# Gated DeltaNet in an encoder step: two heads per transposition, scales folded into the decay factors, the first inverse made on GpSimd

## The chip, the cores and the metric

One core of a Trainium2 chip runs the whole step in one launch. The core has TensorE (PE: matrix products, into PSUM), VectorE (DVE), ScalarE (ACT), GpSimd (POOL, which cannot read PSUM) and SyncE (SP, which issues transfers here). Each runs its own instructions in order and waits on semaphores for the others. The metric is the device time of one execution in microseconds (us).

## What is computed

One layer of a streaming encoder over 1024 prompt tokens and 8 x 16 decode tokens: RMS norm, one input projection, chunk-band softmax attention and a gated DeltaNet side by side, gates, projections, and an MLP. Only the DeltaNet is touched. Cut to what matters, with L = 64 tokens to a chunk, 4 heads, dk = dv = 128:

```
q, k = l2_normalize(q), l2_normalize(k);  q = q * dk ** -0.5
gc = cumsum(g);  decay[i, j] = exp(gc[i] - gc[j]) for j <= i, else 0
a_mat = where(strict, beta[:, None] * (k @ k.T) * decay, 0) + eye(L)
u, w = solve(a_mat, [v * beta, k * beta * exp(gc)])        # unit lower triangular
qk = (q @ k.T) * decay;  q_dec = q * exp(gc);  k_dec = k * exp(gc[-1] - gc)
for each chunk in order:                                    # the scan over the state s
    v_new = u - w @ s
    o = q_dec @ s + qk @ v_new
    s = s * exp(gc[-1]) + k_dec.T @ v_new
```

## The kernel before, in words

The program runs in stages: norm and input projection, attention, the delta stage (`stage_delta`, L1098), and a long tail (projections, gates, MLP). The projection's outputs lie in DRAM (`proj`). The convolved q, k and v of the delta stage come back as `C` (`d_c`; two buffers, `C[0]` loaded during attention, L739).

The delta stage has 18 chunks, two of decode tokens (n = 0, 1) and 16 of the prompt, in **groups** of four, `GROUPS` (L1105): 0 to 3, 4 to 7, 8 to 11, 12 to 15 and 16, 17. The text calls them the first to the fifth (last) group. For each chunk, two pairs of heads at a time, the kernel goes through `steps(n)` (L1114):

- `pair`: TensorE makes k k^T and k q^T; DVE multiplies them by the decay factors `E` into `KQ` (L1579); POOL multiplies by the masks of the first two block levels into `M` (L1390).
- `turn`: TensorE turns k and v so that tokens lie on partitions (L1738), one head in each half of the partitions; ACT scales v into `U0` (L1478); DVE makes `kbe` and `kd` (L1591, L1592). POOL scales an identity into `S0` (L1407).
- `x0`: TensorE multiplies the first mask block by `S0` (L1744), DVE forms the first inverse from it (L1599) into `DD`.
- `x0t`: TensorE transposes it (L1749), ACT copies (L1483). POOL makes the other mask blocks and `QK` (L1394, L1400).
- levels 1 to 5 (`1a`, `1b` and so on): TensorE (L1760), ACT copy (L1495), TensorE (L1768), DVE subtraction (L1611). The inverse doubles its block size.
- `solve`: TensorE gives w and u, and ACT copies them (L1493).

`E`, `KQ` and the masks thus hold the decay alone; the factor beta / |k|^2 (`s_`, `negs`) goes in at `x0` and through `S0`.

Once per group come `decay` (exponents of `E`; POOL L1373, TensorE, ACT L1457), `sums` (squares of q and k on POOL, L1364; on ACT in the first group, L1462; their sums on TensorE, L1711; a copy to `rows` on DVE, L1563) and `cols` (the sums as columns, TensorE L1717; a root on ACT, L1467; small steps on DVE, L1567 to L1571).

The scan over the state goes on beside the steps of the group after: each prompt chunk has `read` (TensorE L1793 and L1797; POOL makes the decayed state `Sd`, L1414; DVE `v_new`, L1621; ACT L1503), `write` (TensorE L1804; DVE adds `Sd` into the state, L1625) and `out` (TensorE L1809; DVE L1630; squares on ACT, L1515). The two decode chunks instead go through `heads` in the first two groups: `mask` (POOL copies w and q into masked tiles, L1422 and L1426), `read` (TensorE L1823; POOL scales the eight states, L1432), `out`, `spread` and `write`. `fin` ends a group's output: `mean` (a root on ACT, L1525), `norm` (DVE L1670), and the turns (TensorE L1850, DVE L1678).

**What sets the order**: one list, `SCHED` (L1171). `schedule` runs through `STEPS` for each group, takes a step for all its chunks, and then what `between(g)` puts behind that step: `scan_places` puts read, write and out of the i-th scan chunk behind steps 2i, 2i + 1 and 2i + 2 of `STEPS`; `finals` stand behind 3b, 4b, 5a and 5b; `decay` behind 2b, `sums` of the next group behind `solve` and its `cols` behind `pair`. Every engine walks this list and does its own share in that order. The loads of `C` are issued by SP (`conv`, L1311), one per group, once the scan has read the buffer's last chunk.

## Time and profile before

| | |
|---|---|
| runs shown | 2028.17, 2032.09, 2030.87 us; median 2030.87 |
| the profiled execution | 2024.21 us, span 2022.5 us, mean granted clock 0.989 |
| busy in the span | PE 1940.6 us (96%), DVE 751.6 (37%), ACT 630.9 (31%), POOL 590.4 (29%) |
| delta stage | from about 782 to 998 us |

Times of rows are us from the start of the span. A row of the timeline has start, duration, engine, line, operation, tiles (out<-in), shape and number of instructions merged into it; in brackets stands how long the engine sat idle before it and what ended that. fp32 products appear as two records each. A row of windows has the busy time of each engine in a stretch, the granted clock of TensorE as a share of 2.4 GHz, the mean busy share of the 16 DMA engines and GB/s.

### The profile page before, as it was taken

Reading aid. Unit: us, or ns where it says so; the run is one execution under the profiler, and the core shown is the slowest. Engines: PE = TensorE matmul, PEld = TensorE weight load, DVE = VectorE, ACT = ScalarE, POOL = GpSimd, SP = SyncE. Lnnn points to the kernel's source line nnn. Section 1 sums busy time; section 2 is a strip of 40 time slices with the busy share of each in tenths; the row PEclk is TensorE's granted clock in tenths of the full one; section 3 lists DMA queues with packets and bytes.
Section 4 is the critical chain, followed back from the end, with each engine's and each line's share of the span. In section 5 each row is a group of like instructions: output and inputs, shape, how many; then the busy total and the mean of one; then the engine's idle time right before and its main releaser. Section 6 shows DMA issues by size and latency. Waiting matters only on the chain. (4 is left out here: it accounts for less than half of the span.)

```text
span 2022.5 us, 34281 instructions
## 1 busy us (share of the span) xinstructions
PE 1940.6 (96%) x14050; PEld 1763.3 (87%) x14050; DVE 751.6 (37%) x1498; ACT 630.9 (31%) x1267; POOL 590.4 (29%) x456
## 2 busy tenths in 40 slices
PE   7999999999998888899799999999999999999998
PEld 7899999999985666678699879999999999999997
DVE  5111777111125664555653191222222222222225
ACT  5101222100015664344443245222222222222222
POOL 3111111111122002644264144333333333333333
PEclk9999999999998998999899999999999999999999
DMA  4322223522227313121253232111111111111114
GB/s 119 108 90 88 76 88 113 216 88 88 88 76 241 112 64 85 60 81 39 64 166 106 94 136 84 42 42 42 42 42 42 42 42 42 43 42 42 42 62 168
DMA packets 159275, 169.22 MB, mean 84 GB/s; under 512 B 14188, under 2 KB 130044, under 8 KB 159151
## 3 DMA queue, kind: packets, MB, share of 16 engines
q1 hardware_dynamic: 152814, 141.52, 22.4%
q10 hardware_dynamic: 6336, 25.96, 3.2%
q8 instruction: 89, 1.46, 0.3%
q14 instruction: 36, 0.29, 0.0%
HBM read 126.84 MB, written 40.55 MB: 83 GB/s over the span
## 5 line engine op out<-in xcount | busy, mean ns | idle before, releaser
L2398 DVE TENSOR_TENSOR t_acc<-t_acc,t_B 128x512 f32<-128x512 f32 x252 | 173.2, 687 | 538.6 <-PE t_B L2504 538.6
L116 PE MATMUL i_ps<-x_hi,i_w_lo 128*128 128x384 f32 x1008 | 337.5, 335 | 0.0
L116 PE MATMUL i_ps<-x_lo,i_w_hi 128*128 128x384 f32 x1008 | 337.4, 335 | 0.0
L116 PE MATMUL i_ps<-x_hi,i_w_hi 128*128 128x384 f32 x1008 | 337.3, 335 | 0.0
L2491 PE MATMUL t_B<-t_merged_hi,t_wm_lo 128*128 128x384 f32 x768 | 256.9, 335 | 1.0 <-POOL t_wm_lo L2081 1.0
L2491 PE MATMUL t_B<-t_merged_hi,t_wm_hi 128*128 128x384 f32 x768 | 256.6, 334 | 0.0
L2491 PE MATMUL t_B<-t_merged_lo,t_wm_hi 128*128 128x384 f32 x768 | 256.6, 334 | 0.0
L106 POOL TENSOR_TENSOR i_w_lo<-i_w_raw,i_w_hi 128x1024 fp32r<-128x1024 f32 x44 | 105.4, 2396 | 433.5 <-ACT i_w_hi L101 433.5
L2081 POOL TENSOR_TENSOR t_wm_lo<-t_raw,t_wm_hi 128x1024 fp32r<-128x1024 f32 x49 | 118.7, 2422 | 296.0 <-ACT t_wm_hi L2156 296.0
L116 PEld LDWEIGHTS i_ps<-x_lo,i_w_hi 128*128 128x128 f32 x1008 | 189.8, 188 | 0.0
L116 PEld LDWEIGHTS i_ps<-x_hi,i_w_hi 128*128 128x128 f32 x1008 | 189.7, 188 | 0.0
L116 PEld LDWEIGHTS i_ps<-x_hi,i_w_lo 128*128 128x128 f32 x1008 | 189.6, 188 | 0.0
L2115 POOL TENSOR_TENSOR t_f_lo<-t_f,t_f_hi 128x384 fp32r<-128x384 f32 x96 | 97.4, 1015 | 212.6 <-ACT t_f_hi L2259 212.6
L101 ACT ACTIVATE i_w_hi<-i_w_raw 128x1024 fp32r<-128x1024 f32 x44 | 46.7, 1061 | 349.2 <-PE i_ps L116 324.4
L2156 ACT ACTIVATE t_wm_hi<-t_raw 128x1024 fp32r<-128x1024 f32 x49 | 51.4, 1051 | 316.5 <-PE t_B L2504 314.6
L482 DVE COPY i_out<-i_ps 128x384 f32<-128x384 f32 x78 | 43.5, 557 | 278.6 <-PE i_ps L116 278.6
L2491 PEld LDWEIGHTS t_B<-t_merged_hi,t_wm_lo 128*128 128x128 f32 x768 | 144.2, 188 | 1.8 <-POOL t_wm_lo L2081 1.3
L2491 PEld LDWEIGHTS t_B<-t_merged_lo,t_wm_hi 128*128 128x128 f32 x768 | 144.2, 188 | 0.6
L2491 PEld LDWEIGHTS t_B<-t_merged_hi,t_wm_hi 128*128 128x128 f32 x768 | 144.2, 188 | 0.0
L2504 PE MATMUL t_B<-t_wm_hi,t_f_lo 128*128 128x512 f32 x306 | 121.2, 396 | 0.0
L2504 PE MATMUL t_B<-t_wm_hi,t_f_hi 128*128 128x512 f32 x306 | 120.1, 393 | 0.0
L2504 PE MATMUL t_B<-t_wm_lo,t_f_hi 128*128 128x512 f32 x306 | 120.0, 392 | 0.0
(355 smaller groups left out, 3471.0 us busy)
## 6 DMA issues: line engine op xcount, KB each, us to landing
proj<-i_out ACTq DMA_DIRECT2D x44, 576.0 KB, 2.8
i_w_raw<-in_w_in SPq DMA_DIRECT2D x44, 512.0 KB, 3.7
t_raw<-in_w_up SPq DMA_DIRECT2D x32, 512.0 KB, 4.1
t_raw<-in_w_down SPq DMA_DIRECT2D x32, 512.0 KB, 3.5
t_gates<-proj SPq DMA_DIRECT2D x48, 192.0 KB, 2.5
a_k_cache<-in_cache_attn_k SPq DMA_DIRECT2D x8, 1024.0 KB, 7.7
a_v_cache<-in_cache_attn_v SPq DMA_DIRECT2D x8, 1024.0 KB, 5.3
d_c<-proj SPq DMA_DIRECT2D x3, 1536.0 KB, 7.1
```

The costliest lines, as they stand in the source:

```text
L101: act.activation(w.hi[s][:, :, :], w.raw[s][:, :, :], ACT.Copy).then_inc(w.hi_made, 1)
L106: pool.tensor_tensor(w.lo[s][:, :, :], w.raw[s][:, :, :], w.hi[s][:, :, :].bitcast(F32), ALU.subtract).then_inc(w.lo_made, 1)
L116: last = pe.matmul(out, a[s][:, c, :], b[:, c, tokens], start=k == 0, stop=k == n - 1)
L482: dve.tensor_copy(st[s][:, g * TG:(g + 1) * TG], ps[3 * s + g][:, 0:TG]).then_inc(free, 1)
L2081: pool.tensor_tensor(flat(lo), flat(raw[n % 2]), flat(h).bitcast(F32), ALU.subtract).then_inc(lo_made, 1)
L2115: pool.tensor_tensor(f_lo[j % 2][a][:, group(g)], f[e % 2][:, :], f_hi[j % 2][a][:, group(g)].bitcast(F32), ALU.subtract).then_inc(f_lo_ma ...
L2156: act.activation(flat(made_in(key)[0]), flat(raw[n % 2]), ACT.Copy).then_inc(hi_made, 1)
L2398: dve.tensor_tensor(a, a, B[(ND * j + d) % 4][:, :], ALU.add).then_inc(added, 1)
L2491: last = pe.matmul(B[5 + e % 3][:, 0:TG], p_[:, cc, :], q_[:, cc, group(g)], start=n == 0, stop=n == 3 * DC - 1)
L2504: done = pe.matmul(B[(ND * min(i, NP_ - 2) + d) % 4][:, :], p_[:, tile(t)], q_[:, cols], start=first and n == 0, stop=last and n == 5)
```

## The change

- `C` is laid out by chunk, so that two heads of one chunk lie side by side: each `conv` load becomes one transfer per chunk with rows of 64 tokens (256 bytes). The loads of `C[0]` become four.
- `turn`: one transposition of 128 x 128 turns two heads, four per chunk where eight products stood.
- `cols` gets a POOL part: `E` is multiplied by `s_`. `kd` takes the product `ers = er * s_`. `S0`, `negs` and the step `x0` go. In `pair`, POOL also makes the first inverse as identity minus the first mask block, into `DD[:, 1]`; `x0t` transposes from there into `DD[:, 0]`.
- `sums` and `cols` of the next group move to the steps 4b and 5b (3a and 3b in the first group); without `x0`, the scan's places move by one step.

Core of the diff:

```diff
     def steps(n):
-        return (["pair", "turn", "x0", "x0t"] + [f"{j}{x}" for j in range(1, levels(n)) for x in "ab"]
+        return (["pair", "turn", "x0t"] + [f"{j}{x}" for j in range(1, levels(n)) for x in "ab"]
                 + (["solve"] if n % 2 else []))
...
         if g:
-            out["pair"].insert(0, ("grp", g, "cols"))
...
         if g + 1 < NG:
             out["2b"].append(("grp", g + 1, "decay"))
-            out["solve"].append(("grp", g + 1, "sums"))
+            out["4b" if g else "3a"].insert(0, ("grp", g + 1, "sums"))
+            out["5b" if g else "3b"].append(("grp", g + 1, "cols"))
...
             def conv(g):
-                ts = first_token(GROUPS[g][0])
-                w = L * len(GROUPS[g])
-                sp.dma_start(C[g % 2][:, :, 0:w], env.proj[3 * AW:3 * AW + CONV, ts:ts + w].rearrange(
-                    "(c p) t -> p c t", p=P)).then_inc(c_in[g % 2], 16)
+                for n in GROUPS[g]:
+                    ts = first_token(n)
+                    sp.dma_start(C[g % 2][:, slot(n), :, :], env.proj[3 * AW:3 * AW + CONV, ts:ts + L].rearrange(
+                        "(c p) t -> p c t", p=P)).then_inc(c_in[g % 2], 16)
...
+                if kind == "grp" and s == "cols":
+                    m = GROUPS[n]
+                    wait(pool, "act", "grp", n, "decay")
+                    wait(pool, "dve", *item)
+                    e = E[n % 2][:, 0:len(m), :, :]
+                    did("pool", pool.tensor_tensor(e, e, bc(s_[:, m[0]:m[-1] + 1, :], 3, L), ALU.mult), item)
+                    continue
...
-                    ins = pool.tensor_tensor(M[k][:, 0:2, :, :], bc(K, 1, 2), bc(env.levc[:, 0:2, :], 2, 2), ALU.mult)
+                    pool.tensor_tensor(M[k][:, 0:2, :, :], bc(K, 1, 2), bc(env.levc[:, 0:2, :], 2, 2), ALU.mult
+                                       ).then_inc(first_blocks, 1)
+                    if n >= 4:
+                        wait(pool, "pe", "prep", solved(n - 4), "solve")
+                    pool.wait_ge(first_blocks, n + 1)
+                    ins = pool.tensor_tensor(DD[k][:, 1, :, :], bc(env.identc[:, :], 1, 2), M[k][:, 0, :, :], ALU.subtract)
...
                     for cc in range(2):
-                        src = C[0][:, 0:HB, L * cc:L * cc + L].rearrange("p h (f r t) -> p h f r t", f=2, r=2)
-                        for r in range(2):
-                            ins = pool.tensor_copy(Qm[:, :, cc, r, :, TS * r:TS * r + TS], src[:, :, :, r, :])
+                        for h in range(HB):
+                            src = head_c(cc, h).rearrange("p (f r t) -> p f r t", f=2, r=2)
+                            for r in range(2):
+                                ins = pool.tensor_copy(Qm[:, h, cc, r, :, TS * r:TS * r + TS], src[:, :, r, :])
...
                     if s == "pair":
-                        wait(dve, "act", "grp", n // 4, "decay")
+                        wait(dve, "pool", "grp", n // 4, "cols")
...
-                            for x, p in XP:
+                            for p in range(2):
                                 a = (2 * i + p) * P
-                                ins = pe.matmul(b[half(x), a:a + P], Cn[:, 4 + 4 * i + 2 * p + x, tok(n)], env.ident[:, :],
-                                                start=True, stop=True)
+                                ins = pe.transpose(b[:, a:a + P], Cn[:, k, 4 + 4 * i + 2 * p:6 + 4 * i + 2 * p, :].rearrange("p x t -> p (x t)"),
+                                                   env.ident[:, :])
```

The order of the instructions. First POOL in the third group, from the decayed state (`d_state_decayed`) of the scan's first chunk on. Before:

```order
L1414 TENSOR_TENSOR d_state_decayed<-d_state,d_g_last 128x512
L1407 TENSOR_TENSOR d_s<-identc,d_vec 128x128 x4
L1414 TENSOR_TENSOR d_state_decayed<-d_state,d_g_last 128x512
L1394 TENSOR_TENSOR d_m<-d_kq,levc 128x512
L1400 TENSOR_TENSOR d_qk<-d_kq,cumc 128x128
L1394 TENSOR_TENSOR d_m<-d_kq,levc 128x512
L1400 TENSOR_TENSOR d_qk<-d_kq,cumc 128x128
L1394 TENSOR_TENSOR d_m<-d_kq,levc 128x512
L1400 TENSOR_TENSOR d_qk<-d_kq,cumc 128x128
L1394 TENSOR_TENSOR d_m<-d_kq,levc 128x512
L1400 TENSOR_TENSOR d_qk<-d_kq,cumc 128x128
L1414 TENSOR_TENSOR d_state_decayed<-d_state,d_g_last 128x512 x2
```

With the change, from the last chunk's mask block (`d_m`) and first inverse (`d_dd`) of `pair` on:

```order
L1403 TENSOR_TENSOR d_m<-d_kq,levc 128x256
L1408 TENSOR_TENSOR d_dd<-identc,d_m 128x128
L1426 TENSOR_TENSOR d_state_decayed<-d_state,d_g_last 128x512
L1412 TENSOR_TENSOR d_m<-d_kq,levc 128x512
L1418 TENSOR_TENSOR d_qk<-d_kq,cumc 128x128
L1412 TENSOR_TENSOR d_m<-d_kq,levc 128x512
L1418 TENSOR_TENSOR d_qk<-d_kq,cumc 128x128
L1412 TENSOR_TENSOR d_m<-d_kq,levc 128x512
L1418 TENSOR_TENSOR d_qk<-d_kq,cumc 128x128
L1412 TENSOR_TENSOR d_m<-d_kq,levc 128x512
L1418 TENSOR_TENSOR d_qk<-d_kq,cumc 128x128
L1426 TENSOR_TENSOR d_state_decayed<-d_state,d_g_last 128x512 x3
```

The second chunk's decayed state stood ahead of the eight mask products and now stands behind them.

Next DVE in the fourth group, from the scan's last state sum (`d_state`) to the group's end: `d_dd` are the subtractions of levels 3, 4 and 5, `d_o` the output sum, and later the norm. Before:

```order
L1625 TENSOR_TENSOR d_state<-d_state_decayed,d_B 128x256 x2
L1630 TENSOR_TENSOR d_o_4851<-d_t_4855,d_B 128x256
L1611 TENSOR_TENSOR d_dd<-d_dd,d_B 128x256 x4
L1665 SCALAR_TENSOR_TENSOR d_vec<-d_vec 128x8
L1611 TENSOR_TENSOR d_dd<-d_dd,d_B 128x256 x4
L1669 RECIPROCAL d_vec<-d_vec 128x8
L1670 TENSOR_TENSOR d_o_4851<-d_o_4851,d_vec 128x1024
L1678 SCALAR_TENSOR_TENSOR oa_ob<-d_B,dgain,d_z 128x4x64 x2
L1611 TENSOR_TENSOR d_dd<-d_dd,d_B 128x128 x4
L1678 SCALAR_TENSOR_TENSOR oa_ob<-d_B,dgain,d_z 128x4x64 x2
```

With the change:

```order
L1631 TENSOR_TENSOR d_state<-d_state_decayed,d_B 128x256 x2
L1617 TENSOR_TENSOR d_dd<-d_dd,d_B 128x256 x4
L1636 TENSOR_TENSOR d_o_4853<-d_t_4857,d_B 128x256
L1671 SCALAR_TENSOR_TENSOR d_vec<-d_vec 128x8
L1617 TENSOR_TENSOR d_dd<-d_dd,d_B 128x256 x4
L1578 COPY d_rows<-d_B 128x128
L1675 RECIPROCAL d_vec<-d_vec 128x8
L1676 TENSOR_TENSOR d_o_4853<-d_o_4853,d_vec 128x1024
L1684 SCALAR_TENSOR_TENSOR oa_ob<-d_B,dgain,d_z 128x4x64 x2
L1617 TENSOR_TENSOR d_dd<-d_dd,d_B 128x128 x4
L1684 SCALAR_TENSOR_TENSOR oa_ob<-d_B,dgain,d_z 128x4x64 x2
```

The output sum has passed behind the subtractions of 3b, right ahead of the mean, and the copy of the next group's sums stands ahead of the norm.

Last POOL in the first group, behind the exponents' products (`d_g_cum`) of the second. Before:

```order
L1373 TENSOR_TENSOR d_g_cum<-cumc,g 128x512
L1422 COPY d_w_masked<-d_wu 128x4x2x16 x4
L1426 COPY d_q_masked<-d_c_53 128x4x2x16 x4
L1432 TENSOR_TENSOR d_states<-d_states,d_g_last 128x1024 x4
L1364 TENSOR_TENSOR d_sq_4853<-d_c_4850 128x1024
L1364 TENSOR_TENSOR d_sq_4854<-d_c_4850 128x1024
```

With the change:

```order
L1386 TENSOR_TENSOR d_g_cum<-cumc,g 128x512
L1369 TENSOR_TENSOR d_sq_4855<-d_c_4852 128x1024
L1369 TENSOR_TENSOR d_sq_4856<-d_c_4852 128x1024
L1377 TENSOR_TENSOR d_decay<-d_decay,d_vec 128x512
L1434 COPY d_w_masked<-d_wu 128x4x2x16 x4
L1439 COPY d_q_masked<-d_c_53 128x2x16 x16
L1445 TENSOR_TENSOR d_states<-d_states,d_g_last 128x1024 x4
```

Squares and the new product stand ahead of the masks, and the copies of q are sixteen.

## Rows read from the trace of the kernel before

**Rows 1.** Windows of the first and the third group.

```profile
core 0: us, PE busy (x) PEld busy (x) DVE busy (x) ACT busy (x) POOL busy (x), PEclk, DMA share, GB/s
791.20:833.67 42.47, 35.22 (x751) 29.89 (x749) 19.11 (x50) 15.04 (x48) 24.87 (x31) 0.95 0.17 44
...
872.89:915.87 42.98, 39.58 (x847) 33.89 (x843) 25.15 (x69) 19.68 (x67) 19.64 (x23) 1.00 0.17 52
```

**Rows 2.** Groups of POOL's instructions, 835 to 970 us: busy us, mean ns of one.

```profile
L1414 POOL TENSOR_TENSOR d_state_decayed<-d_state,d_g_last 128x512 f32<-128x512 f32 x13 | 13.5, 1040 | 10.6 <-DVE d_state L1625 10.6
...
L1407 POOL TENSOR_TENSOR d_s<-identc,d_vec 128x128 f32<-128x128 f32 x14 | 5.7, 435 | 0.2
```

**Rows 3.** Timeline and group rows of TensorE's steps turn, x0 and output turn.

```profile
876.03 3.66 PE L1738 MATMUL d_B<-ident,d_c 128*64 128x128 f32 x64
...
880.26 1.44 PE L1744 MATMUL d_B<-d_s,d_m 64*64 64x64 f32 x32
...
949.00 0.63 PE L1850 MATMUL d_B<-ident,d_o 128*128 128x128 f32 x4 [1.01 <-DVE d_o L1670]
...
L1850 PE MATMUL d_B<-ident,d_o 128*128 128x128 f32 x24 | 3.8, 283 | 2.7 <-DVE d_o L1670 2.7
```

**Rows 4.** Timeline, front of the third group.

```profile
874.10 2.79 POOL L1390 TENSOR_TENSOR d_m<-d_kq,levc 128x256 f32<-128x256 f32 x4 [13.76 <-DVE d_kq L1579]
...
882.94 1.28 POOL L1394 TENSOR_TENSOR d_m<-d_kq,levc 128x512 f32<-128x512 f32 x1
...
886.21 0.75 DVE L1625 TENSOR_TENSOR d_state<-d_state_decayed,d_B 128x256 f32<-128x256 f32 x2 [1.30 <-PE d_B L1804]
...
887.61 0.66 PE L1793 MATMUL d_B<-d_state,d_wu 128*64 128x128 f32 x8
...
889.51 1.06 POOL L1414 TENSOR_TENSOR d_state_decayed<-d_state,d_g_last 128x512 f32<-128x512 f32 x1
...
891.45 1.15 PE L1760 MATMUL d_B<-d_dd,d_m 64*64 64x64 f32 x32
```

**Rows 5.** Timeline: level 3b of the second group; mean chain of the fourth.

```profile
857.38 0.40 PE L1768 MATMUL d_B<-d_x,d_dd 64*64 64x64 f32 x8
...
942.04 0.42 DVE L1630 TENSOR_TENSOR d_o<-d_t,d_B 128x256 f32<-128x256 f32 x1 [1.40 <-PE d_B L1809]
...
943.21 1.28 ACT L1525 ACT_TABLE_LOAD   x1
...
944.62 0.76 ACT L1495 ACTIVATE d_x<-d_B 128x128 f32<-128x128 f32 x4
```

**Rows 6.** Timeline of TensorE, end of the fourth group: 5a, solve, sums.

```profile
946.85 1.14 PE L1760 MATMUL d_B<-d_dd,d_m 64*64 64x64 f32 x32
...
951.29 0.66 PE L1778 MATMUL d_B<-d_dd,d_kbe 64*128 64x64 f32 x8
...
956.00 0.64 PE L1711 MATMUL d_B<-d_sq,pick 128*32 128x128 f32 x16
```

**Rows 7.** Timeline of POOL in the first group: q's masks, the states.

```profile
816.05 1.00 POOL L1426 COPY d_q_masked<-d_c 128x128 f32<-128x128 f32 x4
...
820.92 7.97 POOL L1432 TENSOR_TENSOR d_states<-d_states,d_g_last 128x1024 f32<-128x1024 f32 x4 [3.87 <-PE d_B L1823]
```

**Rows 8.** Windows while 1 KB, 512-byte and 4-byte rows landed; POOL's waits (timeline).

```profile
895.00:901.00 6.00, 6.00 (x153) 5.05 (x150) 3.69 (x10) 3.59 (x11) 0.00 (x0) 1.00 0.84 261
938.00:942.00 4.00, 4.00 (x98) 3.48 (x96) 2.29 (x6) 2.53 (x6) 0.00 (x0) 1.00 0.72 199
19.00:23.50 4.50, 3.66 (x31) 3.27 (x29) 3.55 (x8) 4.43 (x10) 3.75 (x3) 1.00 1.38 47
...
856.59 3.75 POOL L1364 TENSOR_TENSOR d_sq<-d_c 128x1024 f32<-128x1024 f32 x2 [6.99 <-DMA d_c<-proj]
...
902.90 3.75 POOL L1364 TENSOR_TENSOR d_sq<-d_c 128x1024 f32<-128x1024 f32 x2 [8.46 <-DMA d_c<-proj]
```

**Rows 9.** Windows of the stage's start and of an idle stretch of TensorE.

```profile
785.30:795.50 10.20, 7.93 (x76) 5.71 (x75) 2.82 (x10) 4.08 (x6) 2.54 (x5) 0.50 1.14 314
828.60:831.30 2.70, 0.00 (x0) 0.00 (x0) 2.30 (x3) 2.37 (x3) 2.70 (x3) 1.00 0.00 0
```

More of the change, by code:

```diff
@@ L1114, in steps @@
     def steps(n):
-        return (["pair", "turn", "x0", "x0t"] + [f"{j}{x}" for j in range(1, levels(n)) for x in "ab"]
+        return (["pair", "turn", "x0t"] + [f"{j}{x}" for j in range(1, levels(n)) for x in "ab"]
                 + (["solve"] if n % 2 else []))
-    STEPS = ["pair", "turn", "x0", "x0t"] + [f"{j}{x}" for j in range(1, len(LEVELS)) for x in "ab"] + ["solve"]
+    STEPS = ["pair", "turn", "x0t"] + [f"{j}{x}" for j in range(1, len(LEVELS)) for x in "ab"] + ["solve"]
     def scan_places(g):
@@ L1175, in has @@
         if kind == "grp":
-            return {"decay": ("pool", "pe", "act"), "sums": ("pool" if n else "act", "pe", "dve"), "cols": ("pe", "act", "dve")}[s].count(eng)
+            return {"decay": ("pool", "pe", "act"), "sums": ("pool" if n else "act", "pe", "dve"), "cols": ("pe", "act", "dve", "pool")}[s].count(eng)
         if kind == "prep":
-            return {"pair": ("pe", "dve", "pool"), "turn": ("pe", "act", "dve", "pool"), "x0": ("pe", "dve"),
+            return {"pair": ("pe", "dve", "pool"), "turn": ("pe", "act", "dve"),
                     "x0t": ("pe", "act", "pool"), "solve": ("pe", "act")}.get(
@@ L1244, in stage_delta @@
         DD = [sb(f"dd{i}", [P, 2, 2, L]) for i in range(4)]
-        S0 = [sb(f"s0{i}", [P, 2, L]) for i in range(4)]
         kbe = [sb(f"kbe{i}", [P, 2, P]) for i in range(4)]
@@ L1259, in stage_delta @@
         vec = sb("vec", [P, 10, NC, 2])
-        eg, er, kn2, r2, s_, negs, nk, bq, ms, rso = (vec[:, i, :, :] for i in range(10))
+        eg, er, kn2, r2, s_, ers, nk, bq, ms, rso = (vec[:, i, :, :] for i in range(10))
         gm = sb("gm", [P, 96])
@@ L1296, in U_of, with head_c, landed @@
             return pairs(WU[n % 8][:, 256:512])
+        def head_c(n, c):
+            return chunk_c(n)[:, slot(n), c, :]
+        def landed(g):
+            return 16 * sum(len(GROUPS[i]) for i in range(2 - g % 2, g + 1, 2))
         def kind_of(n):
@@ L1401, in _ @@
                                              ALU.mult)
-                elif s == "turn":
-                    k = slot(n)
-                    wait(pool, "dve", "grp", n // 4, "cols")
-                    if n >= 4:
-                        wait(pool, "dve", "prep", n - 4, "x0")
-                    ins = pool.tensor_tensor(S0[k][:, :, :], bc(env.identc[:, :], 1, 2), bc(s_[:, n, :], 2, L), ALU.mult)
                 elif kind == "scan":
@@ L1591, in _ @@
                         dve.tensor_tensor(kbe[k][:, :, :], pairs(B[k][:, 0:256]), bc(eg[:, n, :], 2, P), ALU.mult)
[L1592 to L1601 removed]
+                        ins = dve.tensor_tensor(kd[n % 8][:, :, :], pairs(B[k][:, 0:256]), bc(ers[:, n, :], 2, P), ALU.mult)
                     else:
@@ L1605, in _ @@
                             wait(dve, "act", "prep", n, "x0t")
-                            wait(dve, "dve", "prep", n, "x0")
+                            wait(dve, "pool", "prep", n, "pair")
                         else:
@@ L1735, in _ @@
                         for i in range(2):
-                            for x, p in XP:
+                            for p in range(2):
                                 a = (2 * i + p) * P
-                                ins = pe.matmul(b[half(x), a:a + P], Cn[:, 4 + 4 * i + 2 * p + x, tok(n)], env.ident[:, :],
-                                                start=True, stop=True)
-                    elif s == "x0":
+                                ins = pe.transpose(b[:, a:a + P], Cn[:, k, 4 + 4 * i + 2 * p:6 + 4 * i + 2 * p, :].rearrange("p x t -> p (x t)"),
+                                                   env.ident[:, :])
+                    elif s == "x0t":
                         wait(pe, "dve", "prep", n, "turn")
-                        wait(pe, "pool", "prep", n, "turn")
+                        wait(pe, "pool", "prep", n, "pair")
                         for x, p in XP:
-                            ins = pe.matmul(b[half(x), p * L:p * L + L], M[k][half(x), 0, p, :], S0[k][half(x), p, :],
-                                            start=True, stop=True)
-                    elif s == "x0t":
-                        wait(pe, "dve", "prep", n, "x0")
-                        for x, p in XP:
-                            ins = pe.matmul(b[half(x), P + p * L:P + p * L + L], DD[k][half(x), 0, p, :],
+                            ins = pe.matmul(b[half(x), p * L:p * L + L], DD[k][half(x), 1, p, :],
                                             env.ident[half(x), half(x)], start=True, stop=True)
```

59 lines of the change are left out of this document (26 added, 33 removed).

## The prediction

> **What bounds the kernel now.** Only the delta stage is touched, so I read its five groups of chunks first, as windows [rows 1]. In the third, TensorE is busy for 39.58 of 42.98 us and no other engine for more than 25.15; the first is looser (35.22 of 42.47). So TensorE sets the pace, with short gaps in which it waits for a chain that runs over the other engines. For such a kernel removed TensorE work is worth its full time only if the chains beside it get no longer. I therefore went on to the durations of GpSimd's instructions [rows 2] and of the TensorE steps at issue [rows 3], and then to the timeline, at four places: the front of the third group [rows 4], the chain between levels 3 and 4 [rows 5], the end of the fourth group [rows 6] and GpSimd in the first [rows 7]. In the third group the reader should see GpSimd start a run of eight mask products only at 882.94 and end it at 889.51, after it has made the decayed state that DVE's sum at 886.21 needs. Last came the transfers of the conv outputs [rows 8].
>
> **What leaves TensorE.** The 32 products of "turn" take 3.66 us for four chunks [rows 3]. Four transpositions took 0.63 us at 949.00, and one alone is 283 ns long, so they start (0.63 - 0.28) / 3 = 0.117 us apart; sixteen take 1.9 us: 1.8 saved per group. Step "x0" goes, with 1.2 to 1.4 us of TensorE (880.26) and DVE's eight blocks of 0.2 us behind it. Over 4.5 groups that is some 8.1 + 5.3 = 13.4 us. GpSimd gains a 1.04 us product per group (priced as the decayed state, the same shape) and a 0.44 us subtraction per chunk in place of the 0.44 us scaled identity [rows 2]; the second is equal in sum but moves from "turn" to "pair".
>
> **Front of the second to fourth groups.** Times here run from the first pair product, 872.89. GpSimd's "pair" starts at 1.2 and is now 4 x (0.73 + 0.44) plus a wait on its own semaphore in each: it ends at 6.1. The decayed state of the first scan chunk is done at 7.1. Before, the second one came next, in step x0, ahead of the mask products [rows 4]. Without x0 its place is the step x0t, behind them: 6.6 us of mask products (882.94 to 889.51) end at 13.7, the decayed state at 14.7, DVE's state sum at 15.5, against 886.21 + 0.75 = 14.1 before. The next read of the scan, at 14.7 before, starts at 15.55. TensorE has run level 1b by then (2.0 us), so it is ahead in work, but DVE does its instructions in order: the four subtractions of 1b (1.82 us) and the output sum stand behind the late state sum, and the second half of the read waits for them until 17.7. Level 2a then starts at 18.2, against 891.45 - 872.89 = 18.56. Its gain of 0.4 us is used up by the scan's last write, which has moved from before 3a to after it. I count the front at zero, although 3.1 us of products are gone.
>
> **Levels 3 and 4.** Before, the last output sum (942.04) came ahead of the subtractions of 3b, so ACT's squares and its table load (943.21, 1.28 us) ran beside them and copies for 4b began at 944.62 [rows 5]. Now that sum stands behind the four subtractions of 3b. After their end: sum 0.4, squares 0.95, table 1.28, root 0.2, and only then the copies. Level 4b ends 33.9 us after the group's start instead of (946.85 - 915.87) = 31.0 [rows 6]: 2.9 us. The squares also come just ahead of the exponential's table load, which I count at 0.2 here.
>
> **End of a group.** The sums (1.0 us of TensorE, 0.65 in the fourth group, whose next group has two chunks) and DVE's 0.42 us copy of them come ahead of the norm product, so the first output turn starts 3.2 us after 4b instead of 949.00 - 946.85 = 2.15. "cols" now waits for DVE's second output block, and "solve" starts 3.8 us after the first turn instead of 951.29 - 949.00 = 2.3 [rows 3, 6]. Against these 2.55 us, sums and cols no longer stand between solve and the next pairs. Net 1.1 us in the third group, 1.5 in the fourth. With the 2.9 that is **+4.0 and +4.4**. In the second group only two scan chunks run; its state sum waits to 14 us in the same way and the exponential's table load then comes behind the squares of a late output: level 3b starts 25.4 us in instead of 857.38 - 833.67 = 23.7 [rows 5], and with 1.1 at the end it is **+2.8**. The last group, with two chunks and no next one, has half the mask products and no table load: **+0.5**.
>
> **First group.** "sums" and "cols" of the second group come before the masks for the decode chunks. Level 3b starts where it did, since GpSimd's squares (3.75 us) end just after level 3a. Behind the solve, ACT copies its results (814.05 to 815.05), then loads the root's table (1.28 us); DVE's five small steps and GpSimd's product follow, to 818.75. Only then come the masks: 1.0 us for w as before, and for q sixteen copies of a quarter of the size where four took 1.0 us [rows 7]. No row has such a copy: they are bounded by 0.06 each (a quarter of the time) and 0.25 each (no cheaper); I take 0.15, so 2.4 us, as an instruction's fixed part is the larger. The masks end at 822.1 instead of 816.05 + 1.00. Behind them TensorE's reads, GpSimd's 7.97 us of state scaling (820.92) and the state sums hang in one chain, so this passes to the end of the group: **+4.9** with 0.2 off for the sums gone from its end.
>
> **Transfers.** Each 1536 KB transfer of 1 KB rows becomes four of 256-byte rows, 6144 rows. Now the 16 DMA engines are busy for 0.84 x 6.0 = 5.0 us of one; 1536 rows of 512 bytes took 0.72 x 4.0 = 2.9; 6144 rows of 4 bytes took 1.38 x 4.5 = 6.2 [rows 8]. So the bounds are 5.0 (bytes alone) and 4 x 2.9 = 11.5 (a row as dear as one of 512 bytes); from 5.0 and 2.9 per 1536 rows a straight line gives 7.5, which I take: +2.5. GpSimd waited 6.99 and 8.46 us for them, nearly from the issue on, and still had the whole of solve to spare; now its squares (3.75 us) are due at 4b. With no lateness the sums end 31.3 and 36.4 us into groups two and three; the transfer is issued when the scan's last read is done, 17.6 and 23.6 us in. That leaves 9.35 and 8.45 us to land. At 9.6 and 11.1 they cost 0.25 + 2.65 = **+2.9**, none at the lower bound and 10.9 at the upper. The fourth group's transfer is half the size and lands in time. The first group's runs in the attention stage, where no wait for a transfer stands; I count it at nothing, with up to 6 us of delay for cache loads that have a whole batch entry (about 20 us) of cover.
>
> Sum: 4.9 + 2.8 + 4.0 + 4.4 + 0.5 + 2.9 = **19.5 us**, on an execution of 2024.2 us (span 2022.5): 2043.7. The median of the runs is 2030.87, 6.7 above it, so the forecast for the median is 2050.4, and I write **2050**.
>
> **Rivals.**
> - *The work taken from TensorE comes through.* If the late state sum and the root chain are covered after all, groups two to five lose 3.1 each (1.5 in the last) and only the masks stay: 4.9 - 10.8 = -6, or 2025. It is decided at one place: the second decayed state of a group would have to end by 10.6 us (when its write is done) instead of 14.7. For it: TensorE is the busiest engine [rows 1]. Against it: GpSimd's 13.5 us up to there are all rows of this trace. Chance 0.09.
> - *No net change*, if the chains behind level 3 and at the end are covered (8.0 less in the third and fourth groups, 2.8 in the second), no transfer is late and half of the masks' delay is hidden: 19.5 - 8.0 - 2.8 - 2.9 - 2.45 = +3.3, 2034. For it: ACT and DVE are busy half of the time at most. Chance 0.07.
> - *Short rows cost what long ones do.* At 11.5 us per transfer the lateness is 10.9 instead of 2.9: 2058. For it: halving the rows from 1 KB to 512 bytes took only two fifths off. Against it: 6144 rows of 4 bytes took 6.2. Chance 0.16. The Trainium skill, "DMA: Bandwidth & Descriptors", section Specifications, gives 512 bytes as the least for line rate and has shorter writes done as read-modify-write; by it this rival would hold. No run here yet shows a row of 256 bytes.
> - *TensorE's clock drops in the first group.* It would idle some 4 us before the masked reads. The granted clock stayed at 1.00 through 2.7 us of idling at 828.6, and was at 0.50 (1.2 GHz) from 785.3 to 795.5, with TensorE busy for 7.93 of the 10.2 us [rows 9]. A fall doubles the reads of 3.6 us: 2054. Chance 0.2.
> - That the step does not do what it says would be seen in "turn": if a two-head transposition took two products' time, 0.23 us, the 1.8 us per group vanish; the front then starts later by that: 2055. Chance 0.03.
>
> **The numbers.** The forecast as it stands has 0.45. Less than 0.2% (4 us, about what a measurement of this kernel can tell from no change) is left to the second rival. The first rival alone is faster: 0.09; same 0.07; slower 0.84. The terms' lower ends (first group 4, second 1.5, third and fourth 2.5 and 3, transfers 0) give 11 us, 2035 on the profiled execution; transfers and clock at their upper ends give 19.5 + 8 + 3.6 = 31, 2062 on the median. Range **2035 to 2062**.
>
> **What would show it.** Right: in the third and fourth groups DVE's state sum waits for GpSimd's decayed state, TensorE's read behind it starts about 15.5 us in, ACT's copies for 4b wait for a root; the masks of the first group end about 5 us later; "turn" takes 1.9 us. Wrong: a third group of 40 us or less, or a second decayed state that nobody waits for. Transfers are judged by GpSimd's wait before its squares and TensorE's before the sums.

## The result, and the profile after

The changed kernel takes 2053.41 us (median of 4 runs, 2050.61 to 2056.57), the kernel before 2029.52 (2026.78 to 2032.09) beside it: a ratio of 1.0121 with a 95% interval of 1.0094 to 1.0147. Forecast were 2050 and slower. The span of the profiled execution went from 2022.5 to 2049.7 us, by 27.2.

The five groups first, as windows of the changed kernel from one first pair product to the next, the last up to the tail's first product (columns as in [rows 1]: length, busy time of each engine, granted clock of TensorE, DMA):

```profile
core 0: us, PE busy (x) PEld busy (x) DVE busy (x) ACT busy (x) POOL busy (x), PEclk, DMA share, GB/s
794.05:843.82 49.77, 37.80 (x686) 30.65 (x684) 16.68 (x46) 14.89 (x49) 28.16 (x45) 0.81 0.18 45
843.82:890.02 46.20, 40.79 (x708) 32.78 (x706) 23.76 (x61) 14.79 (x51) 19.51 (x22) 0.87 0.48 116
890.02:939.17 49.15, 40.21 (x764) 33.74 (x762) 22.13 (x61) 19.03 (x66) 21.05 (x24) 0.94 0.22 45
939.17:985.05 45.88, 37.94 (x757) 32.31 (x755) 22.21 (x61) 18.26 (x65) 18.46 (x24) 0.96 0.14 31
985.05:1027.40 42.35, 29.66 (x502) 23.75 (x501) 20.14 (x53) 14.61 (x60) 14.07 (x15) 0.94 0.05 14
```

The same view of the kernel before, the three groups that [rows 1] leave out:

```profile
core 0: us, PE busy (x) PEld busy (x) DVE busy (x) ACT busy (x) POOL busy (x), PEclk, DMA share, GB/s
833.67:872.89 39.22, 37.28 (x791) 31.07 (x787) 24.85 (x68) 15.92 (x53) 18.08 (x21) 1.00 0.46 137
915.87:956.57 40.70, 38.45 (x846) 33.66 (x842) 24.65 (x69) 18.31 (x65) 17.50 (x23) 1.00 0.13 35
956.57:998.72 42.15, 31.47 (x552) 25.35 (x548) 23.20 (x63) 15.01 (x61) 13.94 (x15) 0.94 0.05 14
```

TensorE has fewer instructions in every group (764 for 847 in the third), yet is busy for longer in the first three: the clock column is the one that changed most. So I split each length in three. A group's length less TensorE's busy time is **waiting**. For the clock the stage is cut into windows of 1 us, and in each the busy time by one minus the granted clock is **lost to the clock**. The rest is **work at full clock**. Changes from before to after, in us:

| | forecast | length | waiting | lost to the clock | work |
|---|---|---|---|---|---|
| first group | +4.9 | +7.30 | +4.72 | +5.02 | -2.44 |
| second | +2.8, transfers +0.25 | +6.98 | +3.47 | +5.85 | -2.34 |
| third | +4.0, transfers +2.65 | +6.17 | +5.54 | +2.78 | -2.15 |
| fourth | +4.4 | +5.18 | +5.69 | +1.71 | -2.22 |
| last | +0.5 | +0.20 | +2.01 | -0.01 | -1.80 |
| stage | +19.5 | +25.83 | +21.43 | +15.35 | -10.95 |

The other 1.4 us lie outside: the stage's first pair product comes 2.85 later, and the tail is 1.5 shorter. The stage's very first product came anywhere from 781.1 to 786.7 us in the fourteen profiles of this study, so I don't read the first of these.

Now the places that the forecast named. The first group, GpSimd and TensorE (timeline):

```profile
820.77 1.04 POOL L1377 TENSOR_TENSOR d_decay<-d_decay,d_vec 128x512 f32<-128x512 f32 x1 [8.46 <-DVE d_vec L1588]
821.76 1.00 POOL L1434 COPY d_w_masked<-d_wu 128x128 f32<-128x128 f32 x4
822.70 2.45 POOL L1439 COPY d_q_masked<-d_c 128x32 f32<-128x32 f32 x16
...
825.20 3.64 PE L1824 MATMUL d_B<-d_states,d_w_masked 128*32 128x128 f32 x64 [3.89 <-POOL d_q_masked L1439]
```

The masks wait behind the product with the scales, the sixteen copies take 2.45 us, and TensorE then needs 3.64 us for the reads that took 1.95 in the kernel before:

```profile
817.11 1.95 PE L1823 MATMUL d_B<-d_states,d_w_masked 128*32 128x128 f32 x64 [0.69 <-POOL d_q_masked L1426]
```

It runs at half its clock there. The front of the third group, with the change:

```profile
893.92 1.97 PE L1744 MATMUL d_B<-ident,d_c 128*128 128x128 f32 x16
...
904.42 1.04 POOL L1426 TENSOR_TENSOR d_state_decayed<-d_state,d_g_last 128x512 f32<-128x512 f32 x1
...
905.56 0.75 DVE L1631 TENSOR_TENSOR d_state<-d_state_decayed,d_B 128x256 f32<-128x256 f32 x2 [4.89 <-POOL d_state_decayed L1426]
...
906.46 0.66 PE L1794 MATMUL d_B<-d_state,d_wu 128*64 128x128 f32 x8 [2.08 <-DVE d_state L1631]
908.02 0.66 PE L1798 MATMUL d_B<-d_state,d_c 128*64 128x128 f32 x8 [0.91 <-DVE d_o L1636]
```

"Turn" takes 1.97 us where it took 3.66 [rows 3]. The state sum waits 4.89 us for the decayed state, and TensorE's read, 16.4 us into the group, waits in turn. Levels 3 and 4 and the end of the same group:

```profile
920.57 1.28 ACT L1540 ACT_TABLE_LOAD   x1
...
922.92 0.76 ACT L1510 ACTIVATE d_x<-d_B 128x128 f32<-128x128 f32 x4
...
923.23 0.69 PE L1769 MATMUL d_B<-d_x,d_dd 64*64 64x64 f32 x8 [2.95 <-ACT d_x L1510]
...
930.64 0.63 PE L1851 MATMUL d_B<-ident,d_o 128*128 128x128 f32 x4 [0.93 <-DVE d_o L1676]
...
933.90 0.64 PE L1723 MATMUL d_B<-sel,d_rows 128*64 128x4 f32 x16 [0.97 <-DVE oa_ob L1684]
934.47 0.66 PE L1779 MATMUL d_B<-d_dd,d_kbe 64*128 64x64 f32 x8
```

The root's table load stands ahead of the copies for 4b (TensorE waits 2.95 us); the norm and the output block hold TensorE twice more; the solve starts 3.83 us behind the first output turn, where 2.3 us were before [rows 3, 6]. The transfer of the fourth group's conv outputs, at its issue and in GpSimd's wait:

```profile
914.12 4.62 SPq L1319 DMA_DIRECT2D d_c<-proj  x4
...
924.20 3.74 POOL L1369 TENSOR_TENSOR d_sq<-d_c 128x1024 f32<-128x1024 f32 x2 [10.88 <-DMA d_c<-proj]
```

and the window in which it ran, with no other transfer (16 engines busy for 0.79 of 11 us):

```profile
914.00:925.00 11.00, 8.03 (x182) 6.87 (x181) 3.82 (x10) 7.02 (x20) 0.80 (x1) 0.91 0.79 145
```

And the clock: the whole inner stage of before and of after, then six stretches of after in which the granted clock fell.

```profile
796.50:993.20 196.70, 175.62 (x3706) 147.84 (x3702) 112.66 (x304) 82.58 (x287) 90.77 (x108) 1.00 0.17 49
```

```profile
796.50:1020.00 223.50, 182.33 (x3374) 149.79 (x3372) 101.15 (x269) 79.84 (x283) 99.43 (x130) 0.92 0.21 49
...
820.80:830.70 9.90, 6.01 (x114) 5.42 (x115) 0.71 (x2) 0.00 (x0) 4.35 (x21) 0.50 0.01 2
837.60:848.10 10.50, 9.45 (x64) 6.57 (x64) 5.29 (x10) 1.09 (x2) 3.88 (x5) 0.51 0.00 0
854.50:858.30 3.80, 3.44 (x46) 3.14 (x48) 0.53 (x2) 1.18 (x4) 3.80 (x6) 0.55 0.02 4
885.50:892.30 6.80, 6.80 (x60) 5.62 (x58) 0.68 (x2) 2.17 (x4) 0.96 (x2) 0.50 0.06 16
923.00:926.60 3.60, 3.37 (x64) 3.37 (x64) 1.26 (x3) 0.68 (x5) 2.40 (x2) 0.53 0.01 2
957.00:960.70 3.70, 3.70 (x56) 3.19 (x52) 0.67 (x2) 2.09 (x9) 0.00 (x0) 0.54 0.02 4
```

Before, TensorE was granted its full 2.4 GHz from 796.5 to 993.2 without a break; after, it falls to 1.2 GHz six times there, each time behind one or several waits.

### The profile page after: what moved, and what is told of

Its sections match the earlier page's. It is cut to its first block and busy times, and to the rows that moved or that the text cites. A ratio compares the mean times of both kernels' runs of the same rounds, so it can differ in the third digit from the quotient of the medians.

```text
span 2049.7 us, 33528 instructions
## 1 busy us (share of the span) xinstructions
PE 1945.5 (95%) x13690; PEld 1761.6 (86%) x13690; DVE 743.3 (36%) x1462; ACT 629.2 (31%) x1267; POOL 596.3 (29%) x473
```

## The experiments

Two theories stand after this. **Waits**: the chains that the forecast named make TensorE wait, and mending them gives their time back. **Clock**: these waits also bring the clock down, so that TensorE loses more than it waits, and a mend pays only when it keeps the clock up. The table has each kernel's groups, its two sums over the stage (split as above, from one execution each) and its median; e1 to e4 have a single run, beside one of 2032.46 for the kernel before. Ratios are taken against runs of the kernel before that stood beside the same runs; its median there was 2026.6 to 2027.2.

| | first | second | third | fourth | last | waiting | lost to the clock | median us |
|---|---|---|---|---|---|---|---|---|
| before | 42.47 | 39.22 | 42.98 | 40.70 | 42.15 | 25.5 | 2.7 | 2029.5 |
| after | 49.77 | 46.20 | 49.15 | 45.88 | 42.35 | 47.0 | 18.1 | 2053.4 |
| e1 masks first | 45.08 | 47.49 | 53.57 | 46.38 | 42.34 | 46.1 | 20.6 | 2052.1 |
| e2 decayed first | 47.78 | 43.53 | 49.85 | 45.53 | 48.12 | 41.1 | 27.5 | 2051.8 |
| e3 mean later | 48.18 | 47.60 | 55.34 | 43.17 | 44.16 | 45.8 | 25.5 | 2053.6 |
| e4 end order | 47.70 | 42.17 | 53.17 | 45.07 | 45.78 | 48.3 | 18.0 | 2049.9 |
| e5 turn alone | 42.51 | 40.09 | 42.02 | 40.31 | 41.64 | 29.5 | 4.3 | 2025.2 |
| e6 move alone | 44.14 | 42.91 | 44.62 | 44.20 | 47.99 | 28.0 | 17.5 | 2037.9 |
| e7 all mended | 41.74 | 42.35 | 41.05 | 40.57 | 43.81 | 31.6 | 10.1 | 2025.7 |
| e8 fill | 48.32 | 48.85 | 52.19 | 49.30 | 45.84 | 23.4 | 8.7 | 2062.3 |
| e9 mended, filled | 41.15 | 40.99 | 44.81 | 39.54 | 40.84 | 21.1 | 6.8 | 2021.8 |
| e10 half fill | 46.81 | 45.44 | 50.09 | 44.42 | 41.96 | 28.9 | 7.1 | 2045.6 |
| e11 no move | 47.72 | 44.00 | 51.49 | 46.61 | 43.81 | 48.3 | 18.3 | 2051.7 |
| e12 sums filled | 41.17 | 42.28 | 41.65 | 39.10 | 41.00 | 20.4 | 2.1 | 2023.2 |

The columns of waiting and of the clock come from one execution, and the clock differs from one to the next. The 29 runs of the kernel before that stood beside e5 to e8 have a mean granted clock of 0.980 to 0.991; the two at 0.980 took 2036.8 and 2038.1 us, the five at 0.991 took 2020.0 to 2024.4. The profiled execution of the kernel before (2024.21 us, 0.989) is thus one that lost little, and the four runs of the changed kernel lie at 0.980 and 0.981. So a difference of a few us in the column of the clock can be chance, but the changed kernel's clock is low in all four.

**e1, the masks first.**

```diff
-            out["5b" if g else "3b"].append(("grp", g + 1, "cols"))
+            out["5b" if g else "4a"].append(("grp", g + 1, "cols"))
```

> The changed kernel with the second group's cols behind the masks of the decode chunks instead of ahead of them. Theory (the masks wait for the root's table, five DVE steps and GpSimd's product): the w masks start when ACT has moved the decode solve, some 3.6 us earlier in the group than now (27.7 us in), so TensorE's masked reads start about 27.5 us into the first group instead of 31.15, and the group is 45 to 46 us long instead of 49.77, about 4 to 5 us off the whole, or up to 3 more if TensorE's clock also stays up. Rival (something else holds the masked reads, or the delay is only passed on to the root and product): the first group stays above 48.5 us, or the second gets longer by what the first loses.

The masked reads start 819.37 - 791.78 = 27.6 us in, and the group is 45.08 long, both as expected. But the whole moved by no more than its scatter: the second group grew by 1.3 us and the third by 4.4, with nothing changed in them. The windows of the first and third group show where:

```profile
791.78:836.86 45.08, 35.77 (x686) 29.45 (x684) 16.61 (x46) 14.90 (x49) 28.17 (x45) 0.88 0.23 56
884.35:937.92 53.57, 44.71 (x765) 37.36 (x763) 22.09 (x61) 19.42 (x66) 21.04 (x24) 0.85 0.18 41
```

The third group has the instructions of the changed kernel, and a granted clock of 0.85 instead of 0.94: 7.4 us are lost to it instead of 2.8.

**e2, the decayed state first**: on GpSimd alone, in its own copy of the list, the read behind x0t is taken out and put back here.

```diff
+                        mine_first.remove(x)
+                        mine_first.insert(mine_first.index(("prep", GROUPS[g][0], "x0t")) + 1, x)
```

> The changed kernel with one step moved on GpSimd alone: the decayed state of the scan read that stands behind x0t is made behind the first chunk's mask products instead of behind all eight. Theory (this late decayed state eats the products removed from TensorE): DVE's state sum in the third and fourth groups, which waited 4.89 and 5.10 us for it, waits for TensorE's write instead; the groups become 46.0 and 42.7 us instead of 49.15 and 45.88, about 3 us each, the second and the last 0 to 1 us each; some 7 us off the whole. Rival (the mask products are needed as urgently: level 2a waits for them instead): under 1 us per group.

The state sum in question now comes 895.99 - 884.27 = 11.7 us into the third group instead of 15.5, and waits for TensorE:

```profile
895.99 0.75 DVE L1637 TENSOR_TENSOR d_state<-d_state_decayed,d_B 128x256 f32<-128x256 f32 x2 [1.31 <-PE d_B L1811]
```

Waiting in the stage falls by 5.9 us, near the 7 expected; but 9.5 more are lost to the clock, and the groups don't get shorter by it (third 49.85 for 49.15, fourth 45.53 for 45.88). The waits theory holds for the wait and fails for the time.

**e3, the mean later.**

```diff
-            out.setdefault(STEPS[at + 2 * i + 2], []).append(("scan", n, "out"))
+            out.setdefault(STEPS[at + 2 * i + 2 + (i == 3)], []).append(("scan", n, "out"))
...
-            for s, item in zip(("3b", "4b", "5a", "5b"), finals(g - 1)):
+            for s, item in zip(("4a", "4b", "5a", "5b"), finals(g - 1)):
```

> The changed kernel with the output of a group's last scan chunk and the mean behind level 4a instead of 3b. Theory (squares, table load and root delay the copies for 4b): TensorE's idle time ahead of 4b (2.95 us in the third group, 2.01 in the fourth, 1.19 and 1.32 in the second and last) falls to about 0.8, so the third group loses 2, the fourth 1.2, the others 0.3 to 0.5: 4 us off the whole. Rival (the root is then late for the norm): the idle time reappears ahead of the output turns and the sum of the groups changes by less than 1 us.

In the fourth group the wait ahead of 4b is gone and the group is 2.7 us shorter. In the third it is gone as well, but the next wait takes its place (TensorE's timeline; the sums' two halves). The group's waiting is as before (8.8 us for 8.9), and the 6.2 us that it is longer come from the clock (10.2 us lost for 2.8):

```profile
923.35 0.64 PE L1717 MATMUL d_B<-d_sq,pick 128*32 128x256 f32 x8 [4.28 <-POOL d_sq L1369]
925.11 1.08 PE L1717 MATMUL d_B<-d_sq,pick 128*32 128x256 f32 x8 [1.12 <-POOL d_sq L1369]
```

GpSimd's squares wait for the transfer of short rows. In the changed kernel the slow mean hid that transfer: it cost only 0.65 and 0.82 us there. The fourth group's transfer has half the bytes, and its sums waited 0.26 us.

**e4, the order at a group's end.**

```diff
-            for s, item in zip(("3b", "4b", "5a", "5b"), finals(g - 1)):
+            for s, item in zip(("3b", "4b", "5a", "solve"), finals(g - 1)):
...
-            out["4b" if g else "3a"].insert(0, ("grp", g + 1, "sums"))
+            out["4b" if g else "3a"].append(("grp", g + 1, "sums"))
```

> The changed kernel with the norm ahead of the next group's sums, and the second output turn behind the solve instead of ahead of cols. Theory (the sums' copy delays the norm, and cols waits for DVE's second output block): TensorE's waits of 0.93 us ahead of the first output turn and of 0.97 us ahead of cols go in the second to fourth groups; each is 1.5 to 2 us shorter, 5 us off the whole. Rival (the output blocks of DVE then stand ahead of the next group's products with the decay factors): the next group's front is later by 0.9 us or more and nothing is won.

The two waits are gone from the second to fourth groups, but for 0.44 us ahead of the fourth's first output turn. Waiting in the stage did not fall (48.3 for 47.0): in the third group the sums now wait 1.44 and 2.10 us for the late squares. The second group is 4.0 us shorter, all of it less loss to the clock (1.7 for 5.9). As a mend it misses; its rival, a later front of the next group, is not shown either.

**e5, the transposition alone**: the kernel before with the new layout of C, its four transfers per group and the two-head `turn` of the change; nothing else.

> The kernel before with C by chunk, four transfers of 256-byte rows per group and the two-head transpositions; x0, the scales, the scan's places, sums and cols as they were; the q masks stay four copies. Theory (only waits and clock of the other parts lose time; 1.8 us of products per group less come through where TensorE sets the pace): TensorE idles no more than before (25.5 us in the stage), the clock stays at 1.00 in groups two to four, each of them 1 to 1.8 us shorter, the whole 5 to 8 us faster. Rival (short rows are late, or TensorE then idles enough for its clock to fall): granted clock under 0.97 in one of these groups, and no gain or a loss of up to 8 us.

Ratio 0.9985 (0.9969 to 1.0001). TensorE's work falls by 6.5 us (I had priced 8.1), but 4.0 come back as waits and 1.6 to the clock; the prompt groups keep a clock of 0.98 to 1.00. The gain of 5 to 8 us that I expected did not come. So this part is harmless, and most of what it saves is waited away.

**e6, the move alone**: the kernel before with the moved `sums` and `cols`.

```diff
-            out["pair"].insert(0, ("grp", g, "cols"))
...
-            out["solve"].append(("grp", g + 1, "sums"))
+            out["4b" if g else "3a"].insert(0, ("grp", g + 1, "sums"))
+            out["5b" if g else "3b"].append(("grp", g + 1, "cols"))
```

> The kernel before with sums and cols of the next group moved to 4b and 5b (3a and 3b in the first group), all else as it was. Theory (the move delays the masks in the first group by the root and five small steps, and norm and cols wait at a group's end): first group 2.5 to 4 us longer, the second to fourth 0 to 1.5 us longer, the whole 4 to 8 us slower, more by the clock if it falls. Rival (the move is free, the loss is in the lack of x0 and in GpSimd's order): within 2 us of before.

Ratio 1.0045 (1.0026 to 1.0064), so the rival falls. But the reason was half wrong: waiting rises by 2.4 us only, the loss to the clock by 14.8 in this execution (2040.9 us at a mean clock of 0.980, the low end of its ten runs at 0.980 to 0.988). Its second and last groups:

```profile
835.55:878.46 42.91, 39.68 (x789) 32.63 (x787) 25.90 (x69) 14.99 (x51) 18.06 (x21) 0.94 0.42 125
967.28:1015.27 47.99, 37.75 (x543) 30.32 (x541) 21.36 (x57) 15.21 (x60) 13.94 (x15) 0.75 0.04 13
```

**e7, all four mended**: e1, e2 and e3, `turn1` behind the solve as in e4, q's masks in four copies again, and

```diff
-            out["4b" if g else "3a"].insert(0, ("grp", g + 1, "sums"))
+            out["5b" if g else "3a"].append(("grp", g + 1, "sums"))
...
+                if s == "solve" and g and g + 1 < NG:
+                    out.insert(-1, ("grp", g + 1, "cols"))
```

> The changed kernel with all four places mended: in the first group cols behind the masks, and q's masks in four copies; GpSimd's decayed state behind the first chunk's mask products; the last scan output and the mean behind 4a; the next group's sums behind 5b, its cols between the two solves, the second output turn behind the solve. Theory (waits cost directly, and bring the clock down besides): TensorE idles 25 to 32 us in the stage instead of 47, loses under 6 us to the lower clock instead of 18, and with 11 us less work the whole takes 2015 to 2028, faster than both kernels. Rival (the clock falls in spite of that): waits under 35 us but 10 us or more lost to the clock, 2033 or more.

Ratio 0.9994 (0.9979 to 1.0010), 2025.7 us: within what was expected of the time, and the waits as expected (31.6), but 10.1 us instead of under 6 lost to the clock, as the rival had it (its 2033 us did not come). The mends together are worth 26 us by the ratios (1.0121 to 0.9994); of each alone, with a single run, nothing clear is shown.

**e8 and e10, fills**: products of no use in the waits of the changed kernel, counts per place as in the expectations. `fill(k)` is

```diff
+                for _ in range(k):
+                    pe.matmul(Z[:, 0:P], env.ident[:, :], env.ident[:, :], start=True, stop=True)
```

> The changed kernel with products of no use on TensorE (identity by identity, 128 x 128, into a free bank) in the places where it waits: 28 and 12 in the first group, 8 in the second, 52 to 59 in the third and fourth, 9 in the last. Theory (TensorE's clock falls because it idles there): the granted clock of the stage is 0.98 or more instead of 0.91, the 18 us lost to it fall under 6, and the whole is 8 to 14 us faster than the changed kernel, 2040 to 2046, though it does more. Rival (the clock falls for another reason, and the added products only delay what waits behind them): clock as now, 2053 or more.

> The changed kernel with half as many products of no use at the same places as in the run with 28, 12, 8 and so on, since those lasted 0.23 us each and overran the waits. Theory (the clock is held up by work in the waits): loss to the lower clock 4 to 9 us instead of 18, groups two to four as long as the changed kernel's less their loss to the clock, the whole 2038 to 2046, 8 to 15 us faster than the changed kernel. Rival (fills cost what they save): 2050 or more.

In e8 the fills overran the waits: a product is two records of 0.12 us, 0.23 together, and the time was missed by far (2062.3, ratio 1.0164, 1.0136 to 1.0192), the loss to the clock too (8.7 us, expected under 6). Its third and fourth groups still answer the question, and e10, with half of it, answers it in its time as well:

```profile
893.20:945.39 52.19, 51.32 (x882) 44.58 (x880) 22.57 (x61) 19.05 (x66) 21.03 (x24) 1.00 0.21 42
945.39:994.69 49.30, 48.48 (x861) 42.85 (x859) 22.60 (x61) 17.89 (x65) 18.46 (x24) 1.00 0.13 29
```

```profile
882.99:933.08 50.09, 46.35 (x823) 38.91 (x821) 22.22 (x61) 19.20 (x66) 21.05 (x24) 0.97 0.22 44
933.08:977.50 44.42, 43.00 (x809) 37.08 (x807) 22.67 (x61) 17.90 (x65) 18.47 (x24) 1.00 0.14 32
```

With the waits filled the clock stays at 1.00 in both groups (e8), and with half the fill the loss in the stage is 7.1 us instead of 18.1. The whole of e10 is 2045.6 us, 7.8 less than the changed kernel, with work added and none taken away: ratio to before 1.0094 (1.0076 to 1.0111), where the change has 1.0121 (the two intervals overlap by little; by the ratios the gain is 5.5 us). The runs that were not profiled agree: the mean granted clock is 0.980 or 0.981 in the four runs of the changed kernel and 0.987 to 0.990 in the four of e10. That the waits bring the clock down is shown by this and by the clock of these groups, and the rival falls.

**e11, the move taken back to the solve**:

```diff
-            out["4b" if g else "3a"].insert(0, ("grp", g + 1, "sums"))
-            out["5b" if g else "3b"].append(("grp", g + 1, "cols"))
+            out["solve"] += [("grp", g + 1, "sums"), ("grp", g + 1, "cols")]
```

> The changed kernel with sums and cols of the next group behind the solve (next to where they were before), all else as changed; the 16 small copies of q stay. Theory (in the first group the move is most of the loss; in the others the late decayed state and the mean chain are): first group 42 to 45 us instead of 49.77; the third and fourth keep the wait for the decayed state and at 4b, and their products with the decay factors now wait for sums, root and GpSimd's product, so they stay 3 us or more above the kernel before; the whole 2040 to 2048. Rival (the move of sums and cols is the whole loss): 2033 or less.

2051.7 us, ratio 1.0130 (1.0108 to 1.0151): the rival falls clearly, and my figure was too low. The first group is 2.1 us shorter, not 5 to 8, since its waits brought the clock down as before (7.6 us lost); the third and fourth wait for the mean still (2.95 us ahead of 4b in the third), and there are new waits for the sums (0.55 us) and, in `x0t`, for GpSimd's first inverses (0.83 and 0.74). This run does not put `cols` back behind the next group's `pair`, since `E` must have the factor first. The loss is not the move's alone (by e6's ratio 9 us of 24), and by e5 not the transposition's. No run has the third part alone (no `x0`, the factor in `E`, the first inverse on GpSimd), so its own share stays open.

**e9 and e12, mended and filled**: e7 with the second group's mean back behind 3b, and fills as long as the waits that are left; e12 fills one wait more.

> The mended kernel (all four places) with the second group's mean back behind 3b, and with products of no use in the waits that are left: 3, 2, 6 and 9 in the first group (0.23 us each), 4 at 3b of the second, 4 ahead of each group's first output turn. Theory (the clock falls when TensorE idles; a fill as long as the wait costs nothing): the 10.1 us that the mended kernel lost to the lower clock fall to 5 or less, the second group is 3 us shorter, and the whole takes 2016 to 2022, 4 to 9 us faster than the kernel before. Rival (the falls come in any case, or the fills delay): 2025 or more.

> The mended and filled kernel with five more products of no use (1.2 us) between the two halves of sums in the second and third groups, where TensorE still waited 1.12 us for GpSimd's squares of the late transfer and its clock then fell for 10 us of the third group (3.8 us lost). Theory (the fall goes with the wait): third group 41 to 42 us instead of 44.8, under 4 us lost to the clock in the stage instead of 6.8, the whole 2016 to 2020. Rival (the fall comes at another wait instead): the loss stays above 6 us, the whole 2021 or more.

e9 takes 2021.8 us, ratio to the kernel before 0.9977 (0.9965 to 0.9989): it beats both kernels, the one before by 0.2%. Its time is as expected; its loss to the clock (6.8 us, expected 5 or less) and its second group (1.4 us shorter than e7's, expected 3) are not. e12 removed the fall that it was made for (third group, e9 and then e12):

```profile
877.90:922.71 44.81, 41.62 (x772) 34.64 (x771) 21.97 (x61) 19.45 (x68) 21.41 (x24) 0.92 0.25 50
```

```profile
877.66:919.31 41.65, 39.63 (x781) 33.44 (x781) 22.03 (x61) 18.98 (x67) 21.53 (x24) 1.00 0.26 53
```

But its time, 2023.2 (0.9985, 0.9973 to 0.9997), is no better than e9's and misses the 2016 to 2020 expected. A profile shows one execution: e9's fall at this place need not be in its others. How often a fall comes at a given place was not measured.

## Why the prediction was right, and where it was not

The sign, the time (2050 for 2053.4) and the places of the waits were right. The sizes were not: two errors nearly cancel, so the closeness of the time is luck.

- **What leaves TensorE.** Forecast 13.4 us, measured 11.0 in the stage; "turn" 1.97 us for 1.9. Right in the main. None of it made a group shorter, as forecast.
- **Front of the groups.** DVE's state sum was forecast behind GpSimd's decayed state, and comes 905.56 - 890.02 = 15.5 us into the third group (forecast: decayed state done at 14.7, sum to 15.5; it starts there). Level 2a starts at 18.6, with some 1 us of that lost to the clock, and at 18.1 in the fourth group (forecast 18.2, before 18.56 [rows 4]). So the gain in products was used up at this place, shown by e2.
- **Levels 3 and 4.** Forecast: copies behind root and table, 4b's end at 33.9 us in the fourth group. Its end is 35.0, 1.7 of it lost to the clock at 957. Shown by e3 in the fourth group.
- **End of a group.** Forecast: solve 3.8 us behind the first turn; measured 3.8 and 3.6.
- **First group.** Forecast: masks end 30.9 us in, 2.4 for q's copies; measured 31.1 and 2.45. Waiting there grew by 4.7 and work fell by 2.4; the other 5.0 of the 7.3 are the clock's.
- **Transfers.** Taken 7.5 us of the DMA engines for 6144 rows of 256 bytes; measured 0.79 x 11.0 = 8.7, between the bounds of 5.0 and 11.5 but above the line. GpSimd starts 10.1 us behind the issue (924.20 - 914.12). The forecast lateness of 2.9 us came as 0.65 + 0.82 = 1.5, since the chains ahead of the sums were longer. The 6.2 us that the forecast read for 6144 rows of 4 bytes hold other transfers too: that window moved 47 GB/s x 4.5 us = 0.21 MB [rows 8], the rows have 0.025. By the Trainium skill, "DMA: Bandwidth & Descriptors", section Specifications, rows under 512 bytes fall short of line rate. The trace agrees: 8.7 us of the engines where 1 KB rows took 5.0 for the same bytes. The rival that gave each short row the full price of a 512-byte one (11.5 us, 10.9 of lateness) fell in this kernel. In e3, with the mean's chain out of the way, the same transfer cost 4.28 + 1.12 = 5.4 us in one group.
- **The clock, the step that failed.** The forecast took the clock as a rival at one place, the first group, at 3.6 us and a chance of 0.2. It fell at six places and took 15.4 us more than before in the profiled executions; between the medians it is less: an estimate of 12 us, if the rest is as in the profiles (23.9 less the 10.5 below and the 1.4 outside the groups). The reason given against it (2.7 us of idling without a fall [rows 9]) was one case read as a rule. On the other side, the chains were overpriced: waiting less the work saved is 21.4 - 10.9 = 10.5 us, and the sum had 19.5 for chains and transfers. Had the clock stayed up, the forecast would have been some 9 us too high.
- **A slip in a rival.** "No net change" takes 8.0 us from the third and fourth groups, which have 4.0 + 4.4 = 8.4; its time stays 2034.

The Trainium skill, "TensorE: Matmul & The Clock Gate", section "HAM oscillation — how this bites in real kernels", has a TensorE that waits between bursts fall to half its clock again and again, and prices this at half of the time at the low clock. The traces agree: 0.50 and 0.51 were granted in the first two stretches above, the reads there took 3.64 us for 1.95, and e10 got time back by filling the waits.

## What to carry to other kernels

In a stage whose TensorE runs at 90% of the time, price a wait at its length and at what it does to the clock behind it: look at the granted clock window by window, and take "it did not fall there" as one observation. Taking work off TensorE without shortening the chains beside it turns the work into waits, and these can cost more than the work did. Mend chains together and look for the wait that stands next (the late transfer behind the slow root); a single mend may show nothing in the time though its wait is gone.

## What was not expected of the hardware

- The clock's fall is not tied to one place or one length of wait. In e9 it fell at 915 us behind a wait of 1.12 us, for some 10 us; before the change a wait of 2.7 us left it at 1.00 [rows 9]; and in the changed kernel itself the third group's 2.08 and 0.91 us passed without a fall at once, while the fourth group's 2.29 and 0.91 were followed by one at 957. What decides is left open. The rows of the changed kernel's fourth group, then of e9:

```profile
955.12 0.66 PE L1794 MATMUL d_B<-d_state,d_wu 128*64 128x128 f32 x8 [2.29 <-DVE d_state L1631]
956.69 0.66 PE L1798 MATMUL d_B<-d_state,d_c 128*64 128x128 f32 x8 [0.91 <-DVE d_o L1636]
```

```profile
913.01 0.64 PE L1745 MATMUL d_B<-d_sq,pick 128*32 128x256 f32 x8 [1.12 <-POOL d_sq L1378]
```

- Issuing four transfers kept SP's queue for 4.62 us; one transfer of the same bytes took 0.37 (at 894.30 in the kernel before). That may be part of the later landing (GpSimd's squares start 10.1 us behind the issue, 902.90 - 894.30 = 8.6 before [rows 8]); no run separates the two.
- A GpSimd copy of 32 elements per partition cost 2.45 / 16 = 0.15 us, one of 128 elements 0.25 (1.00 / 4 [rows 7]): a quarter of the data for three fifths of the time.
